# The order of the seven down products, their slices in pairs, and three smaller moves in an encoder layer

## The edit

1. ScalarE, in each chunk of the gate and up products: the copy of g0 comes ahead of S3's high part. Before, that high part closed the chunk before.
2. The down products go P1, P2, P6, P7, P4, P5, P3. The slices of a product go in pairs: third 0 of slice 0, third 0 of slice 1, third 1 of slice 0, and so on; the operand slots and the evacuations follow suit. Weights are split three thirds ahead, and the ring has two more places.
3. T3 is made first (GpSimd, with no wait for a product), T2 = T3 + B11 (VectorE), T4 (GpSimd, after P2's operand), T1 = B22 - T2 (GpSimd, after P6's operand). P6's weights take two adds on GpSimd and two loads, P5's one add to what is kept of P6.
4. The squares of the first half, their sum and the residual come earlier, spread over the thirds of P5 and P3; half of the first half's scaling by the root goes to GpSimd; three squares of the second half are summed by ones instead of two.
5. The scores of both sub-heads are issued by turns, matmul by matmul.

```diff
-P1, P2, P5, P6, P7, P4, P3 = range(7)
+P1, P2, P6, P7, P4, P5, P3 = range(7)
...
+def wd_part(m):
+
+    product, j = divmod(m, 3 * DPAIRS)
+    pair, k = divmod(j, 6)
+    return product, 2 * pair + k % 2, k // 2
...
+OPERANDS = {6: (0,), 8: (1, 2), 9: (3, 4), 10: (5, 6), 11: (7, 8)}
+SLICE_AT = {66: 0, 69: 1, 70: 2, 73: 3, 74: 4, 76: 5, 77: 6, 79: 7}
...
             def chunk(c):
                 n = c + 1
                 copy_out(c, "g0")
+                if c > FIRST + 1:
+                    op_high(c, "S3")
                 op_high(n, "A11")
                 copy_out(c, "u1")
                 copy_out(c, "g1")
...
                 gate_silu(c, 1)
                 op_high(n, "S4")
                 copy_out(c, "u0")
-                op_high(n, "S3")
...
             def t2_add(p):
 
-                dve.wait_ge(down_ready, op_n(P5, p))
-                dve.wait_ge(h_done, NT * (2 * p + 1) + 2)
+                dve.wait_ge(t341_added, p + 1)
                 b = h_block("B11", p)
-                dve.tensor_tensor(b, h_block("B22", p), b, ALU.subtract).then_inc(t24_added, 1)
...
+                dve.tensor_tensor(b, h_block("B12", p), b, ALU.add).then_inc(t2_added, 1)
...
+                if m + WD_LEAD < WD:
+                    weight_low(m + WD_LEAD)
+                if 14 <= m < 20:
+                    for p in range(2 * (m - 14), min(2 * (m - 14) + 2, CP)):
+                        t2_add(p)
+                if m in SLICE_AT:
+                    k = SLICE_AT[m]
+                    if k % 2 == 0:
                         scale(0, k)
-                        add_residual(0, k)
...
+                    add_residual(0, k)
+                    if k:
                         low(0, k - 1)
...
+                if product == P6:
                     pool.wait_ge(stash_in[d], 16 * (HIDDEN + 1))
                     pool.tensor_tensor(kept, kept, raw_w, ALU.add).then_inc(wd_added, 1)
-                elif product == P6:
-                    pool.wait_ge(wd_ready, 3 * (DPAIRS * P5 + d) + m % 3 + 1)
-                    pool.tensor_tensor(kept, kept, raw_w, ALU.subtract).then_inc(wd_added, 1)
+                    pool.wait_ge(wd_added, wd_added_n(m) - 1)
+                    pool.tensor_tensor(kept, kept, wd_third(wd_raw_2, m), ALU.subtract).then_inc(wd_added, 1)
...
             pool.wait_ge(reloaded, 16 * (len(SPILLED) + 1))
-            pool.wait_ge(h_done, NT * (HIDDEN - 1))
+            for p in range(CP):
+                t3_add(p)
+            for m in range(24, 36):
+                weight_add(m)
+            for m in range(36, 48):
+                weight_add(m)
+                if m - 36 < CP:
+                    t4_add(m - 36)
             for p in range(CP):
                 t1_add(p)
...
                 for c in range(2):
...
+                    for n, (q, k) in enumerate(((qdh, kh), (qdh, kl), (qdl, kh))):
+                        for r in range(2):
+                            half_rows = slice(HD * r, HD * r + HD)
+                            last = pe.matmul(DS[r][:, c, :], q[half_rows, unit % 2, 0:P], k[half_rows, half(c)], start=n == 0,
+                                             stop=n == 2, skip_group_check=True)
```

More of the change, by code:

```diff
@@ L233 @@
 DPAIRS = KC // 2
-P1, P2, P5, P6, P7, P4, P3 = range(7)
-DOWN_UNITS = 7 * DPAIRS
+P1, P2, P6, P7, P4, P5, P3 = range(7)
 THIRDS = [slice(0, 4), slice(4, 8), slice(8, CP)]
+WD = 7 * 3 * DPAIRS
 DOWN_OPS = 12
-WD_EARLY, WD_LATE = 7, 6
-WD_SWITCH = 3 * (5 * DPAIRS + 1)
-WD_ADDED = [u for u in range(DOWN_UNITS) if u // DPAIRS in (P5, P6, P7, P3)]
+WD_EARLY, WD_LATE, WD_LEAD = 7, 6, 3
+WD_MIDDLE, WD_SWITCH = 3 * DPAIRS * P4, 3 * DPAIRS * P5 + 6
+WD_ADDS = {P6: 2, P7: 1, P5: 1, P3: 1}
+def wd_part(m):
+    product, j = divmod(m, 3 * DPAIRS)
+    pair, k = divmod(j, 6)
+    return product, 2 * pair + k % 2, k // 2
 def wd_slot(m):
-    return m % WD_EARLY if m < WD_SWITCH else WD_EARLY + (m - WD_SWITCH) % WD_LATE
+    if m >= WD_SWITCH:
+        return WD_EARLY + 2 + (m - WD_SWITCH) % WD_LATE
+    n = m % WD_EARLY
+    return n + 4 if m >= WD_MIDDLE and n in (3, 4) else n
 def wd_before(m):
@@ L263, in wd_added_n @@
 def wd_added_n(m):
-    return 3 * WD_ADDED.index(m // 3) + m % 3 + 1
+    return sum(WD_ADDS.get(wd_part(k)[0], 0) for k in range(m + 1))
 def op_n(product, p):
@@ L273, in act_out_n, with unit_done @@
 def act_out_n(product, d):
-    return DPAIRS * (P1, P5, P6, P4).index(product) + d + 1
+    return DPAIRS * (P1, P6, P7, P4).index(product) + d + 1
 def dve_out_n(product, d):
-    return DPAIRS * (P2, P7, P3).index(product) + d + 1
-def unit_done(u):
-    return 3 * (u + 1)
+    return DPAIRS * (P2, P5, P3).index(product) + d + 1
+def unit_done(product, d):
+    return 3 * DPAIRS * product + 6 * (d // 2) + 4 + d % 2 + 1
+OPERANDS = {6: (0,), 8: (1, 2), 9: (3, 4), 10: (5, 6), 11: (7, 8)}
+OUT_SQ = [(0, k) for k in range(KC)] + [(1, (k + DPAIRS) % KC) for k in range(KC)]
+SLICE_AT = {66: 0, 69: 1, 70: 2, 73: 3, 74: 4, 76: 5, 77: 6, 79: 7}
 LATE_RING = 20
@@ L292 @@
 LANDED_BEFORE = [32 + 16 * KC] * NT + [32] * (KC - NT) + _landed
-LANDED_BEFORE += [wd_landed(3 * DOWN_UNITS - WD_EARLY + n) for n in range(WD_EARLY)] + [0]
+LANDED_BEFORE += [wd_landed(WD - WD_EARLY + n) for n in range(WD_EARLY)] + [0]
 LATE_N = {p: n for n, p in enumerate(LATE)}
@@ L416, in build_program @@
         wd_places += [shared - 4 * 2 * 4 * P * (2 - k) for k in range(2)]
+        wd_places += [block_22 + half_block // 2 + 4 * 2 * 4 * P * k for k in range(2)]
         wd_places += [h_at + 4 * 2 * 4 * P * k for k in range(WD_LATE)]
@@ L789, in load_down @@
             def load_down(m):
-                product, d = divmod(m // 3, DPAIRS)
-                th, before = THIRDS[m % 3], wd_before(m)
+                product, d, third = wd_part(m)
+                th, before = THIRDS[third], wd_before(m)
                 if m >= WD_EARLY:
@@ L890, in _ @@
                 load_back(k)
-            for m in range(7, 3 * DOWN_UNITS):
+            for m in range(7, WD):
                 if m == 12:
@@ L894, in _ @@
                         load_stash(d)
-                elif m == 57:
+                elif m == WD_MIDDLE - 3:
                     sp.wait_ge(down_ready, op_n(P7, CP - 1))
-                    for k in range(KC):
+                    for k in range(DPAIRS):
                         load_again(0, k)
                 elif m == WD_SWITCH:
[L900 to L903, removed]
+                    sp.wait_ge(down_ready, op_n(P5, CP - 1))
+                elif m == WD_SWITCH + WD_LATE:
+                    sp.wait_ge(wd_used, WD_SWITCH)
+                    for k in range(DPAIRS, KC):
+                        load_again(0, k)
                     for k in range(KC):
@@ L1045, in chunk_1, with down_third @@
                             input_sums()
[L1047 to L1065, removed]
+            def down_third(m):
+                product, d, third = wd_part(m)
+                if third == 0:
+                    if product == P1:
+                        pe.wait_ge(copied, copy_n(HIDDEN - 2, "u0"))
+                        pe.wait_ge(combined, combined_n(HIDDEN - 2, 2))
+                    elif product == P2:
+                        pe.wait_ge(copied, copy_n(HIDDEN - 1, "u0"))
+                        pe.wait_ge(combined, combined_n(HIDDEN - 1, 2))
+                    elif product in (P5, P3):
+                        pe.wait_ge(y_dve, dve_out_n({P5: P2, P3: P5}[product], d))
+                    else:
+                        pe.wait_ge(y_act, act_out_n({P6: P1, P7: P6, P4: P7}[product], d))
+                pe.wait_ge(wd_ready, m + 1)
+                for p in range(THIRDS[third].start, THIRDS[third].stop):
                     if d == 0:
@@ L1216, in diff_scores, with both_scores @@
                     pe.wait_ge(k_lo_v, e)
[L1217 to L1222, removed]
+                pe.wait_ge(ds_read, 3 * e + 1)
+                pe.wait_ge(tail_lo, e + 1)
+                for c in range(2):
+                    last = split3(pe, DS[2][:, c, :], qth[:], qtl[:], kh[:, half(c)], kl[:, half(c)], start=True, stop=True)
+                last.then_inc(ds_full, 1)
+            def both_scores(e):
+                unit = SB_UNITS + e
+                pe.wait_ge(q_lo, unit + 1)
+                pe.wait_ge(k_lo, k_lows(unit, 0))
+                if e:
+                    pe.wait_ge(k_lo_v, e)
+                    pe.wait_ge(ds_read, 3 * e)
+                else:
                     pe.wait_ge(zs_ready, NSTEP)
-                else:
                     pe.wait_ge(arg_ready, NSTEP)
                 for c in range(2):
[L1227 to L1233, removed]
+                    for n, (q, k) in enumerate(((qdh, kh), (qdh, kl), (qdl, kh))):
[3 more added lines that the diff above has]
+                                             stop=n == 2, skip_group_check=True)
+                last.then_inc(ds_full, 2)
             def turn(e, g):
@@ L1321, in _ @@
                     product(c, op)
```

(131 more changed lines are left out.)

180 lines of the change are left out of this document (57 added, 123 removed).

## What the kernel has to compute

```python
def swiglu(x, w_gate, w_up, w_down):
    return (jax.nn.silu(x @ w_gate) * (x @ w_up)) @ w_down
...
    w = attn_map(q1, k1) - lam * attn_map(q2, k2)      # diff_attention: two sub-heads of 64
    return jnp.einsum('bhqk,bkhd->bqhd', w, v.astype(jnp.float32))
...
    h = x + 0.5 * rms_norm(swiglu(rms_norm(x, ff1_pre_g), ff1_w_gate, ff1_w_up, ff1_w_down), ff1_post_g)
    mix, rows = token_mixer(rms_norm(h, mix_pre_g), past, w_in, lam_q1, lam_k1, lam_q2, lam_k2,
                            subln_g, w_out, lam_init)
    h = h + rms_norm(mix, mix_post_g)
    h = h + 0.5 * rms_norm(swiglu(rms_norm(h, ff2_pre_g), ff2_w_gate, ff2_w_up, ff2_w_down), ff2_post_g)
    return rms_norm(h, final_g), rows
```

## Baseline

| what | before |
|---|---|
| median of 3 executions | 1169.49 us (1169.31 to 1228.1) |
| the profiled execution's own time | 1167.2 us |
| its span, slowest core (all cores 1150.8 to 1165.4) | 1165.4 us |
| TensorE busy (matmuls) | 1094.5 us, 94% |
| VectorE, ScalarE, GpSimd busy | 654.0, 459.1, 389.7 us |
| granted TensorE clock, mean of the slowest core | 0.980 |
| down products, from the first matmul to the last | 464.2 to 699 us, 924 matmuls of 128x512 |
| distance of two matmuls of 128x512 in a run without waits | 0.23 us |
| GpSimd's weight adds for P6 (stash minus raw), mean of one | 1.43 us |
| VectorE's low part of an operand, 128x512, shortest and longest | 0.68 and 1.78 us |
| ScalarE waiting for GpSimd's op_sum, 100 to 464 us | 71.0 us in 51 waits |

### Its profile

How to read it: one execution, slowest core, us unless ns; L and a number is a source line. 1 busy time by engine, 2 the same in 40 slices (tenths; PEclk the granted TensorE clock), 3 DMA queues, 4 the chain that set the end, 5 groups by cost and what they waited for, 6 DMA issues and landing times.

```text
span 1165.4 us, 15730 instructions; the slowest of 8 cores (1150.8 to 1165.4 us)
## 1 busy us (share of the span) xinstructions
PE 1094.5 (94%) x5980; PEld 938.1 (80%) x5980; DVE 654.0 (56%) x955; ACT 459.1 (39%) x844; POOL 389.7 (33%) x272
## 2 busy tenths in 40 slices
PE   7999999999999999979999996898999999999996
PEld 5787877787777778757778775787999988999996
DVE  6874455545445556478968687676655435332202
ACT  7853333333333334343443644445454332230001
POOL 0344444344444433644551645521131212000001
PEclk9999999999999999979999998999999999999998
DMA  9411121211212122823357331121211310899830
GB/s 268 151 55 54 46 75 44 72 55 46 73 46 75 44 73 75 265 59 93 91 159 244 115 114 41 70 84 51 71 62 44 107 44 3 270 335 327 296 119 19
DMA packets 53722, 126.21 MB, mean 108 GB/s; under 512 B 6288, under 2 KB 12944, under 8 KB 53520
## 3 DMA queue, kind: packets, MB, share of 16 engines
q1 hardware_dynamic: 53648, 125.21, 34.5%
HBM read 120.43 MB, written 4.75 MB: 107 GB/s over the span
## 4 chain that ended last, share of the span: by engine, by line
PE 39%; DVE 12%; issue 5%; POOL 4%; ACT 2%; DMA 1%; SPq 0%; DVEq 0%; ACTq 0%; POOLq 0%
PE ps L1135 13%; PE ps L1289 7%; DVE down_ops L2025 4%; PE ps L967 4%; PE ps L1311 3%; PE ps L968 3%; PE ps L969 3%; DVE wd_low L2018 2%; PE ps L1163 2%; PE ps L1269 1%; DMA wd_raw<-wd 1%; POOL squares L2696 1%; POOL wd_raw L2689 1%; DVE x L2072 1%; DVE resid L2064 1%
## 5 line engine op out<-in xcount | busy, mean ns | idle before, releaser
L1983 DVE TENSOR_TENSOR op_lo<-op_sum,op_hi 128x512 fp32r<-128x512 f32 x117 | 94.2, 808 | 132.4 <-POOL op_sum L2628 127.8
L967 PE MATMUL ps<-operands_a,op_hi 128*128 128x512 f32 x352 | 138.4, 393 | 7.2 <-DVE operands_a L2012 7.2
L968 PE MATMUL ps<-operands_a,op_hi 128*128 128x512 f32 x352 | 137.9, 392 | 0.0
L969 PE MATMUL ps<-operands_a,op_lo 128*128 128x512 f32 x352 | 137.6, 391 | 0.0
L967 PE MATMUL ps<-down_ops,wd_high 128*128 128x512 f32 x308 | 124.3, 404 | 13.6 <-DVE down_ops L2025 12.1
L968 PE MATMUL ps<-down_ops,wd_high 128*128 128x512 f32 x308 | 121.7, 395 | 0.0
L969 PE MATMUL ps<-down_ops,wd_low 128*128 128x512 f32 x308 | 121.6, 395 | 0.0
L967 PE MATMUL ps<-operands_b,op_hi 128*128 128x512 f32 x240 | 95.7, 399 | 17.6 <-ACT h_last L1500 10.5
L1483 ACT ACTIVATE op_hi<-op_sum 128x512 fp32r<-128x512 f32 x117 | 73.2, 627 | 90.7 <-POOL op_sum L2628 77.8
L969 PE MATMUL ps<-operands_b,op_lo 128*128 128x512 f32 x240 | 94.9, 395 | 0.0
L968 PE MATMUL ps<-operands_b,op_hi 128*128 128x512 f32 x240 | 94.4, 393 | 0.0
(11 more groups left out here) (299 smaller groups left out, 2356.5 us busy)
## 6 DMA issues: line engine op xcount, KB each, us to landing
wd_raw<-wd SPq DMA_DIRECT2D x56, 256.0 KB, 2.7
w<-wg SPq DMA_DIRECT2D x22, 512.0 KB, 10.4
w<-wu SPq DMA_DIRECT2D x22, 512.0 KB, 10.1
w<-wd SPq DMA_DIRECT2D x22, 512.0 KB, 5.3
a_raw<-wg SPq DMA_DIRECT2D x22, 256.0 KB, 3.5
a_raw<-wu SPq DMA_DIRECT2D x22, 256.0 KB, 4.3
wd_raw<-wd SPq DMA_DIRECT2D x28, 192.0 KB, 2.4
op_sum<-wg SPq DMA_DIRECT2D x20, 256.0 KB, 2.7
```

The lines of the kernel that those rows point to most:

```text
L967: pe.matmul(out, wa, xa, start=start, stop=False, skip_group_check=True)
L968: pe.matmul(out, wa, xb, start=False, stop=False, skip_group_check=True)
L969: return pe.matmul(out, wb, xa, start=False, stop=stop, skip_group_check=True)
L1983: dve.tensor_tensor(op_lo[:, op_slot(op), :, :], op_fp32(c, op), op_hi[:, op_slot(op), :, :].bitcast(F32), ALU.subtract).then_inc(op_ready, 1)
```

## On the chip

The kernel now needs 1.4% more time.

The changed kernel took 1183.38 us, the median of 4 executions (1178.85 to 1191.06). Against the kernel before, timed on the same chips, the ratio is 1.0139, with a 95% interval from 1.0091 to 1.0186: about 16 us slower, and outside the predicted range. The ratios here compare fast executions alone; some of either kernel, as the 1228.1 us of the kernel before, are slow because the cores of one die run longer at a lower granted clock.

A forecast was written before the change was run, and what follows sets the result against it. TensorE was taken to wait on ScalarE's late copy, GpSimd's adds and VectorE's slowed splits; 1169.5 - 15 (copy) - 8 (P1 to P2) + 4 (P6, P7) - 8 (squares) - 2 (scores) = 1140.5, said as 1142 us, range 1125 to 1161 us.

The forecast's parts named there:

- the copy: Gate and up products: ScalarE's late copy out of PSUM, put ahead of S3's split, removes 15 of TensorE's 17.1 us of waits.
- the charge for P6, P7 and P4: Down products: GpSimd's adds, 34 us in P6 and 33 us in P7, mostly covered by the lead; 4 us charged.
- the residual inside P3: Down products: the first half's residual done during P3, with no cost charged for P3.
- of the 17.1 us I take 15 off: Gate and up products: 17.1 us of TensorE waits, nearly all before S2, of which the early copy saves 15 us.
- P1 to P2: Down products: leaving GpSimd eleven of 22 adds at this change ends TensorE's idle and low clock, giving back 8 us.
- I charge 4 us: P6 and P7: the cost left after a lead of six thirds, 15 us, covers most of GpSimd's adds.
- the lead of six thirds: P6 and P7: weights made 15 us ahead, taken to cover most of GpSimd's 34 and 33 us of adds.
- the start of the sum of squares: After the last product: the second half's first sum of squares, at 714.4 us before, should start 8 us earlier.
- the scores: Scores by turns: 48 matmuls that overlap in part already give 2 us.
- The strongest way to the other side: P6 and P7: GpSimd always busy, VectorE splits 1.7 us, both 10 to 15 us behind per product, clock falls; about 1172 us.

## Afterwards

### Why the prediction was wrong

I had predicted 1142 us, and the ratio of 1.0139 to the kernel before is about 1185 us. The main cause is the work that VectorE, ScalarE and GpSimd got between the down products, which made TensorE wait for its weights. The down products take 258 us from first to last start where they took 232, while what precedes them kept its length and what follows them lost 11 us. With the down products of before and the rest of the gate and mixer changes the kernel took 0.9928 of the time before. Of the forecast's terms, three failed: the copy (15 us expected, none gained), the charge for P6, P7 and P4 (4 us, measured 17.6), and the residual inside P3, put at nothing (17.6 us). P5, not charged either, took 1.5 us more; with the loads of the second half's residual issued later it took 30.8 us, less than the 31.5 us of before.

**ScalarE's copy ahead of S3's split, counted at -15 us: measured at nothing.** I had counted on TensorE's waits in the gate and up products going away once ScalarE copies g0 out of PSUM ahead of its part of S3's split. The step that failed was "of the 17.1 us I take 15 off". I had taken the last thing that stood ahead of the late copy for the thing that made it late. With this move and the scores by turns alone, the down products began no earlier (462 us against 458). When GpSimd's scaling of the silu was cut to one column, all of TensorE's waits there went and the down products began at 438 us. That and the chain of one chunk in the timeline say that the period of a chunk was set by a loop through GpSimd's scaling and sums, VectorE's split and gate sum, and ScalarE's silu; the copy came 2.7 us sooner behind the silu, and the silu 2.2 us later against TensorE. Whether the cut helped by a shorter loop or by a freer GpSimd was not tried.

**P1 to P2, counted at -8 us: -11 us.** The expectation was that fewer GpSimd adds at the start of P2 would keep TensorE supplied and its clock up. The mechanism held. With eleven GpSimd adds out of that time P2 took 30.9 us in place of 40.5, P1 31.1 in place of 32.3, and the granted clock stayed at 1.00 where it had been 0.54 and 0.78.

**P6 and P7, "I charge 4 us": +13 us, and +4.5 us in P4, which I had not charged at all.** I had counted GpSimd's own time, 34 and 33 us against 30 us of products, and taken the lead of six thirds (a third is 3 or 4 blocks of a slice's weights) to cover it; but the splits run only three thirds ahead. What I left out of the sum, and put only into the sentence on the other side, is that VectorE's splits take 1.4 to 1.8 us in place of 0.68 while GpSimd adds; in P4, where GpSimd had only T1's adds to do while TensorE waited, this alone cost TensorE 4.5 us. With T4's and T1's 22 adds cut to one column, P7 and P4 went from 37.4 and 34.4 to 29.9 us each, and the kernel from 1.0139 to 1.0055 of the time before. With P6's second add cut, P6 went from 39.2 to 31.0 us. In P6 and P7 neither run parts GpSimd's own lateness from VectorE's slower splits. The Trainium skill, SBUF — State Buffer, section "Who interferes with whom", has the rule that a VectorE instruction with two inputs in SBUF contends with a GpSimd instruction that reads SBUF, and one with a single SBUF input does not. The trace agrees: in P6 the add of a PSUM bank to y kept 0.68 us while GpSimd was adding, and the splits took 1.57 us.

**P3, not charged: +17.6 us, the largest single term.** I took "the first half's residual done during P3" for free, as most of it was in P3 before as well. It was: the kernel before did five of its eight slices within a P3 of 34.3 us, in groups behind the splits of three thirds of weights. But now the slices stand one by one between single thirds of weights. Each is a round trip of VectorE, ScalarE and VectorE; GpSimd's scalings and square adds stand between its weight adds, and only three thirds of weights are made ahead. TensorE waited seven times, 17.5 us in all, for a weight's low part. With the slices taken out of the products, P3 took 36 us in place of 52. The loads queued ahead of P3's weights were worth 2 us of P3, and GpSimd's early square adds some 3 us. What lets the grouped slices of the kernel before hide, where these do not, was not tried by itself.

**Behind the products, counted at -8 us for the start of the sum of squares and -2 us for the scores: -11 us.** The total was right, but composed otherwise. The sum of squares starts 10 us sooner behind the last product, but the first K projection (the mixer's keys) only 3.6 us sooner, as a split of its weights now stands last there (4.5 us of wait); the rest comes after it, and 3 to 4 us of it from the scores by turns, which were counted at 2. And it was not earned: with the slices done behind the products the same 16 us came back there, and the kernel's time was the same, 1.0136.

**Chances and range.** The strongest way to the other side, as I had put it, was both helpers falling behind in P6 and P7, at 1172 us. That is what happened there, if milder (13 us for both); with P4, P3 and the missing 15 us of the copy it became more than that sentence held. Those 1172 us lay outside my own range, whose upper end was 1161 us, although the price, 1.78 us for a split beside a busy GpSimd, was known from the start of P2 in the kernel before, and the adds counted for P6 and P7 filled GpSimd's time. The measured ratio falls into "within 2%", to which I had given 0.34 against 0.62 for faster by over 2%.

### What to carry to other kernels

Price an operation moved to GpSimd twice: its own time, and 0.7 to 1.1 us for each VectorE instruction of 128x512 fp32 with two SBUF inputs that runs beside it. Its own time is not fixed either: in the changed kernel's down products (core 3) a GpSimd add of 128x512 took 1.29 us with VectorE idle and 1.73 us with VectorE at work all along (medians). If a wait goes away only because the work in front of it was moved, look for the loop that sets the period before counting it; cutting one suspected engine's work to a column shows that in one run. Work that is spread between the weights of a product saved nothing here, as the engines' queues held the weights behind it: compare the stage and its tail together, as here 52 + 24 us against 35 + 40, and both against the 34 + 27 us of the kernel before, which put the weights of a whole slice ahead of each group of such work.

### What the runs showed of the hardware that I had not expected

The matmuls of the two sub-heads run side by side as soon as they alternate. Twelve of them in the changed kernel's core 6, of which four pairs show (x2 is two instructions):

```profile
939.06 0.49 PE L1258 MATMUL ps<-kh,qdh 64*128 64x512 f32 x2
939.39 0.40 PE L1258 MATMUL ps<-kl,qdh 64*128 64x512 f32 x2
...
939.86 0.40 PE L1258 MATMUL ps<-kh,qdh 64*128 64x512 f32 x2
940.09 0.40 PE L1258 MATMUL ps<-kl,qdh 64*128 64x512 f32 x2
```

A pair starts every 0.23 us, the distance of single matmuls of 128 rows, and twelve matmuls take 1.67 us from the first start to the last end. Issued one sub-head after the other they overlapped only in part: 2.2 us for twelve in three of the four groups of the kernel before, and twice 1.66 us in the fourth, whose two halves stood apart. That makes 3.3 us in all, close to the 3.5 to 4.4 us that the end of the kernel gained with the scores by turns.

The Trainium skill, TensorE: Matmul & The Clock Gate, section "The mechanism", states that weight loads overlap with running matmuls only where their row groups differ. The trace does not bear out the "only": in P3 of the changed kernel (core 3) a matmul of 128 rows starts at 684.05 us and the next at 684.28 us, and the load of the next one's 128 rows of weights runs from 684.06 us for 0.19 us. What the order by turns adds is that the matmuls themselves start in pairs.
